# One chain of five columns in place of two reciprocal-root chains per tile, in both phases of a decoder step

## The chip, the core and the metric

The kernel runs on one NeuronCore of a Trainium2 chip. Its engines run side by side and meet through semaphores: TensorE (PE in the rows; PEld its weight loads, PEq its sequencer), VectorE (DVE), ScalarE (ACT), GpSimd (POOL) and SyncE (SP; SPq its DMA queue). The metric is the device time of one launch in microseconds (us); the median of several runs is compared, and lower is better.

## The reference, cut to what matters

One layer of a hybrid decoder. A prompt of 2048 rows behind 16 learned rows, and 8 sample rows with 64 cached pages of 128 keys each, are normed, projected, run through two groups of heads, projected back and normed again:

```python
def rms_norm(x, w):
    y = x * lax.rsqrt(jnp.mean(x * x, axis=-1, keepdims=True) + EPS)
    return y * w
...
xn = rms_norm(h, norm_w)                         # root per row of x
proj = xn @ w_in                                 # 8 groups of 512 columns
# four attention heads: softmax(Q1 K1) V - lam * softmax(Q2 K2) V
o_att = rms_norm(diff_attention(...), subln_w)   # root per row and head
y_att = o_att * silu(gate_att)
# four recurrent heads: S_t = diag(f_t) S_{t-1} + (1 - f_t) i_t, o_t = S_t^T q_t
o_rec = rms_norm(o_rec, hgrn_norm_w)             # root per row and head
y_rec = o_rec * silu(gate_rec)
h = h + concat(y_rec, y_att) @ w_out
y = rms_norm(h, final_norm_w)                    # root per row of h
```

## The kernel before

Every engine has its own list of instructions, written out by hand; what couples the lists are the waits in them. The rows are cut into 16 tiles of 128. There are two phases.

**Phase A** (0 to about 1060 us) is the attention group. A loop runs over the tiles t = 0 to 15 and in each over four heads. Beside head h of tile t the engines do pieces of the projections of tile t + 1 (TensorE's `filler`, ScalarE's `filler_a` and `filler_b`), and VectorE does the sample rows' key products: eight slots of two cached pages (`key_slot`, L1374 and L1379), fed by a two-place ring that SyncE fills. Tiles 0 to 7 have their scores in one piece, tiles 8 to 15 in two. In each head VectorE takes the row maximum (`row_max`), ScalarE the exponents, VectorE joins the two softmaxes (`join`), TensorE turns the result (L465) and multiplies it by V (`values`, L480).

Two roots fall to VectorE in every tile of phase A. `norm_a(t-1)` runs in head 0 of tile t: two instructions, the ten dependent ones of `newton` on four columns, and four multiplications into `oh`; then the semaphore `normed` rises. TensorE's `values(t,0,0,0)` waits for it, since it writes over PO, which norm_a reads. `chain_x(t+2)` runs at the end of head 2: one instruction and the same ten on one column, from `ssx`, the sum of squares of the rows of x of tile t + 2. ScalarE makes that sum in `square_a`, in head 2 ahead of `v_out`. `scale_x(t+2)` uses the root in head 3. ScalarE's `k_out` (L1017) empties PSUM after the first of the four projections of tile t + 1; in tiles 1 to 7 this projection stands in one piece ahead of the first turn of head 0. SyncE loads x (`next_x`) behind the first two key loads of a tile.

**Phase B** (about 1080 to 2100 us) is the recurrent group and the output projection, `b_tile(t)` for t = 0 to 15, and then a tail for the last 24 rows. VectorE again has eight key slots per tile. `head_norm` is at the tile's head (four columns, ten dependent instructions), `final_norm(t-1)` at its end (one column, ten more, and one multiplication over 1024 columns, L1765), which frees the rows for their store by GpSimd. Tiles 0, 4, 8 and 12 and the tail open a new sample: `d_front` and `d_back` pass small results to and fro between VectorE and TensorE.

Each of these dependent instructions passes through `link`, which waits for its own semaphore before the next.

Of the kernel before, what the change touches and what calls it, by code (L numbers as in the profile page):

```python
# [14 lines left out]
P = 128  # L15
D = 1024
# [142 lines left out]
def build(nc, x_prompt, x_sample, cache_k, cache_v, state_hgrn, page_table, meta_tokens, norm_w, w_in, w_out,  # L159
# [23 lines left out]
    with ExitStack() as ctx:  # L183
# [29 lines left out]
        xT = sb("xT", [P, DC, P])  # L213
        gw = sb("gw", [P, 2, G])
        ssx = sb("ssx", [P, 2])
        rsb = sb("rsb", [P, 3, 4])
        rsx = sb("rsx", [P, 2])

        qX = sb("qX", [P, G])
# [770 lines left out]
        def _(act):  # L990
# [10 lines left out]
            def square_a(i):  # L1001

                act.wait_ge(ax_in, 32 * i)
                act.activation(squares(i) if i > 2 else squares(1), xbuf[:, :], ACT.Square, accum_out=ssx[:, 0:1]).then_inc(a_ss, 1)

            def x_out_a(j):
                act.wait_ge(pw_full, pw.done(("xa", j)))
# [89 lines left out]
            def filler_b(t, h):  # L1097

                j = t + 1
                if h == 0 and t % 4 == 0:  # L1100
                    a_exponent(t // 4)
                    stage_p(t, t // 4)
                elif h == 0 and len(cuts(t)) == 2 and j < NT:
                    kT_out(j)
                elif h == 1 and j < NT:
                    q_out(j)
                    if t % 4 == 0:
                        kT_out(j)
                elif h == 2:
                    need(act, normed, t)  # L1110
                    if j + 1 < NT:
                        square_a(j + 2)
                    if j < NT:
                        v_out(j)
                elif h == 3 and j < NT:
                    qT_out(j)
                    gate_out(j)
                    if j + 1 < NT:
                        x_out_a(j + 1)
# [215 lines left out]
        def _(ve):  # L1335
# [15 lines left out]
                link(ve.tensor_scalar(xh, ss, inv_n, EPS, ALU.mult, ALU.add))  # L1351
                newton(dst, xh, t)

            rs = rsb[:, 0, :]

            def chain_x(j):
                ve.wait_ge(a_ss, j + 2)
# [2 lines left out]
            def scale_x(j):  # L1360
                ve.wait_ge(pw_full, pw.done(("qT", j - 1)))
                ve.wait_ge(k_st, 32 + 16 * j)
                ve.scalar_tensor_tensor(out=U[:, :], in0=xbuf[:, :], scalar=rsx[:, 0:1], in1=normw[:, :],
                                        op0=ALU.mult, op1=ALU.mult).then_inc(a_xn, 1)

            def per_head(dst, w4, rows=P):
# [64 lines left out]
            def norm_a(t):  # L1431

                ve.wait_ge(sq_done, H * (t + 1))
                xh = rsb[:, 1, :]
                link(ve.scalar_tensor_tensor(out=e4[:, :], in0=s1[:, t % 2, :, 0], scalar=EPS, in1=s1[:, t % 2, :, 0],
                                             op0=ALU.mult, op1=ALU.mult))
                link(ve.scalar_tensor_tensor(out=xh, in0=ssO[:, t % 2, :], scalar=1.0 / P, in1=e4[:, :], op0=ALU.mult, op1=ALU.add))
                newton(rs, xh, rsb[:, 2, :])
                if t:
                    ve.wait_ge(y_st, 16 * t)  # L1440
                else:
                    ve.wait_ge(k_st, 32)
                for h in range(H):
                    a = slice(h * P, (h + 1) * P)
                    last = ve.scalar_tensor_tensor(out=oh[:, a], in0=PO[:, a], scalar=rs[:, h:h + 1], in1=gw[:, t % 2, a],
                                                   op0=ALU.mult, op1=ALU.mult)
                last.then_inc(normed, 1)
# [145 lines left out]
            for t in range(NT):  # L1593
                g = t // 4
                opens = t % 4 == 0
                two = len(cuts(t)) == 2
                for h in range(H):
                    s = 2 * h
                    after_h = (t, h + 1, 0) if h + 1 < H else (t + 1, 0, 0) if t + 1 < NT else None
                    if opens:  # L1600
                        if h == 0:
                            d_query(g)
                            if g:
                                d_max(g)
                                a_max_all(g)
                        elif h == 1:
                            a_close(g)
                        elif h == 2 and g:
                            a_close_out(g)
                            d_sum(g)  # L1610
                    if two:
                        row_max(t, h, 1)
                        if h == 3:
                            if t + 2 < NT:
                                scale_x(t + 2)
                            if opens:
                                a_weights(g)
                        elif h == 0 and opens:
                            a_query_out(g)
                            a_subtract(g)  # L1620
                        else:
                            key_products(t, s, g)
                        weights(t, h)
                        join(t, h, 0)
                        join(t, h, 1)
                        if h == 0:
                            norm_a(t - 1)
                        if h == 3:
                            gate_a(t + 1)
                        elif h == 0 and opens:  # L1630
                            key_slot(t, s, g)
                        else:
                            key_sums(t, s, g)
                        if h < 3:
                            key_slot(t, s + 1, g)
                    else:
                        if not (opens and h == 0):
                            key_slot(t, s, g)
                        weights(t, h)
                        join(t, h, 0)  # L1640
                        if h == 0 and opens:
                            a_query_out(g)
                            a_subtract(g)
                            key_slot(t, s, g)
                        if h == 0 and t:
                            norm_a(t - 1)
                        if h == 3:
                            scale_x(t + 2)
                            if opens:
                                a_weights(g)  # L1650
                            gate_a(t + 1)
                        else:
                            key_slot(t, s + 1, g)
                    if h == 2 and t + 2 < NT:
                        chain_x(t + 2)
                    if after_h:
                        row_max(*after_h)
                    if h == 3:
                        if two:
                            key_slot(t, s, g)  # L1660
                        key_slot(t, s + 1, g)
# [21 lines left out]
                link(ve.scalar_tensor_tensor(out=dst, in0=dst, scalar=1.0, in1=z, op0=ALU.add, op1=ALU.mult))  # L1683
                per_head(dst, w4, rows).then_inc(g_ev, 1)

            def head_norm(out, src, src_ready, value, gates, r4, after, rows=P, inc=True):
                ve.wait_ge(src_ready, value)
                rsqrt(r4, ssR4[0:rows, :], 1.0 / P)
                for h in range(H):
                    last = ve.scalar_tensor_tensor(out=out[:, h * P:(h + 1) * P], in0=src[:, h * P:(h + 1) * P],  # L1690
                                                   scalar=r4[:, h:h + 1], in1=gates[:, h * P:(h + 1) * P],
# [67 lines left out]
                hv = hbuf[0:rows, :].rearrange("p (a n) -> p a n", a=2)  # L1759
                ve.tensor_tensor(hv, hv, PS[0:rows, 0:2, :], ALU.add).then_inc(h_add, 1)  # L1760

            def final_norm(t, rows=P):
                ve.wait_ge(ssH, t + 1)
                rsqrt(rs[0:rows, 0:1], ssx[0:rows, 1:2], 1.0 / D)
                ve.scalar_tensor_tensor(out=hbuf[0:rows, :], in0=hbuf[0:rows, :], scalar=rs[0:rows, 0:1], in1=fw[0:rows, :],  # L1765
                                        op0=ALU.mult, op1=ALU.mult).then_inc(y_out, 1)

            def b_tile(t, g, first=False):
# [13 lines left out]
                    ve.wait_ge(m_made, 43)  # L1782
                key_slot(it, 0, g)
                if not first:
                    head_norm(ycat[:, 0:G], PO[:, :], ssR, t, gwB, rs, yB)
                ve.wait_ge(proj, 4 * n + 1)
                ve.tensor_copy(U[:, G:D], PS[:, 1, :]).then_inc(k_ev, 1)
                if opening:
# [55 lines left out]
                                                   in1=PS[:, SU_BANK, a], op0=ALU.mult, op1=ALU.add)  # L1844
                last.then_inc(s_upd, 1)
                key_slot(it, 7, g)
                if not first:
                    final_norm(t - 1)

            for g in range(4, 8):  # L1850
                b_tile(4 * (g - 4), g, first=(g == 4))
# [2 lines left out]

            d_front(8)
            n = NT
            head_norm(ycat[:, 0:G], PO[:, :], ssR, NT, gwB, rs, yB)
            ve.wait_ge(proj, 4 * n + 1)
            for j in range(4):
                last = ve.tensor_copy(U[0:TR, G + j * P:G + (j + 1) * P], PS[32 * j:32 * j + TR, 1, 0:P])  # L1860
# [84 lines left out]
        def _(pool):  # L1945
# [136 lines left out]
            for t in range(1, NT - 1):  # L2082
                pool.wait_ge(y_tr, 2 * t + 2)
                pool.dma_start(ycat[:, G:D], y_att_dram[t + 1]).then_inc(ya_load, 16)
                pool.wait_ge(y_out, t + 1)
                pool.dma_start(yp[t * P - 16:t * P, :], hbuf[0:16, :]).then_inc(yb_st, 16)
                pool.dma_start(yp[t * P:t * P + 112, :], hbuf[16:P, :]).then_inc(yb_st, 16)
                pool.wait_ge(yb_st, t * 32 + 16)
                load_x(pool, hbuf, hx_load, t + 1)
            pool.wait_ge(k_used, after(8 * 2 * NT, TWO_FREE))  # L2090
            tail_quad(pool, mybir.EngineType.Pool, 1)
            for q in (3, 5, 7):
                pool.wait_ge(proj, 4 * NT + 1 + q // 2)
                tail_quad(pool, mybir.EngineType.Pool, q)
# [13 lines left out]
        def _(sp):  # L2108
# [41 lines left out]
                load_x(sp, xbuf, ax_in, it + 2)  # L2150

            with sp.Fori(0, 4) as it:
                slots(it, ORDER_K, lambda: next_x(it))
            with sp.Fori(4, NT - 2) as it:
                slots(it, ORDER_K, lambda: next_x(it))

            slots(NT - 2, ORDER_K)

# [113 lines left out]
```

## Time and profile before

| | |
|---|---|
| device time, three runs | 2187.20, 2190.04, 2196.93 us; median 2190.04 |
| span of the profiled execution | 2182.9 us |
| its own time | one of those three, not marked; it lies 4.3 to 14.0 us above the span |
| mean granted clock of TensorE | 0.950 of full |
| TensorE matmuls, weight loads | busy 90% and 55% of the span |
| VectorE, ScalarE, GpSimd | busy 74%, 24% and 10% |
| DMA | mean 163 GB/s |

The span runs from the first to the last instruction. Matmul time is modelled and runs over at its ends, so 90% is no measure of how far TensorE is from its peak. What counts for this change is where TensorE stands still and who ends its waits.

### The profile page before, as it was taken

What the parts mean: (1) busy time and instruction counts of PE and PEld (TensorE: products, weight loads), DVE (VectorE), ACT (ScalarE), POOL (GpSimd) and SP (SyncE); (2) the same over time, 40 slices, a digit from 0 to 9 for tenths busy, and PEclk for the clock granted to TensorE, in tenths of its full rate; (3) what the DMA queues carried; (4) which work ended last, traced back from release to release, by engine and by line L of the source; (5) the groups of instructions that cost most, each with busy time, mean ns of one, the idle gap of its engine ahead of it and who ended that gap; (6) DMA issues with size and microseconds to landing.
All of it is one profiled execution on the core that took longest, in us unless ns stands there. A gap on an engine that the chain in (4) does not pass through costs nothing.

```text
span 2182.9 us, 31864 instructions
## 1 busy us (share of the span) xinstructions
PE 1966.8 (90%) x9722; PEld 1208.4 (55%) x9722; DVE 1623.6 (74%) x3480; ACT 520.2 (24%) x1290; POOL 228.4 (10%) x443
## 2 busy tenths in 40 slices
PE   7899899997988898896879999899989999999987
PEld 4445455544544445453546776666657776666543
DVE  3688777776777777877577886888788886888753
ACT  2233333332433244343201111111111111111110
POOL 1000121111111111111210000000000000000020
PEclk9899999989999899997879999999999999999978
DMA  6354456534434334454444553555545553555563
GB/s 228 113 169 156 161 199 200 188 116 156 158 126 147 118 112 145 160 204 160 149 156 150 187 181 104 190 187 179 169 140 181 177 188 98 189 188 171 187 226 121
DMA packets 165760, 356.56 MB, mean 163 GB/s; under 512 B 21040, under 2 KB 25920, under 8 KB 165600
## 3 DMA queue, kind: packets, MB, share of 16 engines
q1 hardware_dynamic: 131536, 240.41, 33.6%
q0 software_dynamic: 34064, 114.19, 15.3%
q8 instruction: 79, 1.29, 0.2%
q14 instruction: 81, 0.66, 0.1%
HBM read 322.52 MB, written 32.00 MB: 162 GB/s over the span
## 4 chain that ended last, share of the span: by engine, by line
PE 35%; DVE 8%; DMA 5%; SPq 2%; issue 2%; ACT 1%; DVEq 0%; ACTq 0%
PE PS L752 18%; PE PS L836 6%; DMA Vt<-in_cache_v_dram 3%; PE PD L512 3%; DVE Kt L1374 2%; DMA Kt<-in_cache_k_dram 2%; DVE sc L1379 2%; SPq L2117 1%; PE PS L873 1%; PE PO L893 1%; PE PS L953 1%; PE PO L894 1%; PE PS L899 1%; PE PS L911 1%; PE PT L767 1%
## 5 line engine op out<-in xcount | busy, mean ns | idle before, releaser
L411 PE MATMUL PT<-W,xT 128*128 128x512 f32 x960 | 441.1, 608 | 1.2 <-ACT xT L1013 1.1
L1374 DVE TENSOR_TENSOR Kt<-Kt,qb 128x1024 f32<-128x1024 f32 x256 | 312.0, 1219 | 42.7 <-DMA Kt<-in_cache_k_dram 42.1
L1379 DVE TENSOR_REDUCE sc<-Kt 128x16 f32<-128x1024 f32 x256 | 312.1, 1219 | 8.0
L752 PE MATMUL PS<-W,normw 128*128 128x256 f32 x1024 | 307.7, 382 | 0.0
L411 PEld LDWEIGHTS PT<-W,xT 128*128 128x128 f32 x960 | 181.2, 197 | 197.3 <-issue 195.3
L836 PE MATMUL PS<-region 128*128 128x512 f32 x512 | 233.7, 599 | 3.6 <-ACT region L1241 3.4
L752 PEld LDWEIGHTS PS<-W,normw 128*128 128x128 f32 x1024 | 196.9, 192 | 27.5
L1050 ACT ACTIVATE Pr<-PS,negm 128x512 f32<-128x512 f32 (+7 forms) x192 | 165.3, 864 | 176.3 <-DVE negm L1393 159.0
L480 PE MATMUL PO<-region,PTs 128*128 128x128 f32 x1088 | 150.8, 290 | 27.5 <-issue 26.6
L480 PEld LDWEIGHTS PO<-region,PTs 128*128 128x128 f32 x1088 | 139.8, 203 | 46.3 <-issue 34.1
L456 PE MATMUL PS<-region,Q 64*128 64x512 f32 (+3 forms) x640 | 152.8, 590 | 11.3 <-ACT Pr L1050 11.3
L512 PE MATMUL PD<-Vt,pst 128*8 128x512 f32 x912 | 125.1, 621 | 38.4 <-DMA Vt<-in_cache_v_dram 38.4
L752 PE MATMUL PS<-W,xbuf 128*128 128x256 f32 x512 | 157.4, 390 | 0.8 <-DVE oX L1675 0.8
L1395 DVE TENSOR_REDUCE negm<-PS 128x1 f32<-128x640 f32 (+3 forms) x64 | 65.4, 1021 | 121.9 <-PE PS L456 121.9
L752 PE MATMUL PS<-W,xT 128*128 128x256 f32 x512 | 152.3, 379 | 0.0
L836 PEld LDWEIGHTS PS<-region 128*128 128x128 f32 x512 | 92.9, 191 | 99.0 <-issue 92.9
L1974 POOL DMA_DIRECT2D Vt<-in_cache_v_dram x192 | 103.5, 539 | 362.9 <-PE PD L512 289.3
L1067 ACT ACTIVATE PTs<-PT 128x512 f32<-128x512 f32 (+3 forms) x160 | 85.1, 532 | 209.2 <-PE PT L465 205.7
L465 PEld LDWEIGHTS PT<-ident,Pr 128*128 128x128 f32 x544 | 64.2, 147 | 122.2 <-issue 106.7
L1393 DVE TENSOR_REDUCE negm<-PS 128x1 f32<-128x1024 f32 (+7 forms) x128 | 103.6, 851 | 25.4 <-PE PS L456 24.6
L465 PE MATMUL PT<-ident,Pr 128*128 128x128 f32 x544 | 97.0, 297 | 24.3 <-DVE Pr L1426 21.0
L752 PEld LDWEIGHTS PS<-W,xbuf 128*128 128x128 f32 x512 | 97.1, 195 | 20.9 <-issue 6.8
(378 smaller groups left out, 2329.7 us busy)
## 6 DMA issues: line engine op xcount, KB each, us to landing
Kt<-in_cache_k_dram SPq DMA_DIRECT2D x512, 256.0 KB, 3.3
Vt<-in_cache_v_dram SPq DMA_DIRECT2D x264, 256.0 KB, 3.5
Vt<-in_cache_v_dram POOLq DMA_DIRECT2D x192, 256.0 KB, 4.0
W<-in_w_in_dram SPq DMA_DIRECT2D x4, 2048.0 KB, 19.2
xT_scratch<-xT POOLq DMA_DIRECT2D x16, 512.0 KB, 6.2
W<-in_w_in_dram POOLq DMA_DIRECT2D x4, 2048.0 KB, 9.9
region<-in_x_prompt_dram POOLq DMA_DIRECT2D x16, 448.0 KB, 4.0
out_dram<-region POOLq DMA_DIRECT2D x16, 448.0 KB, 3.9
```

What stands on the lines that cost most here:

```text
L411: mm = pe.matmul(Pj, xT[:, c, :], W[:, b, c, :], start=(c == 0), stop=(c == DC - 1))
L456: mm = pe.matmul(PS[:, 2 * s + a, 0:n], Q[rows, h, :], KT[rows, h, first + o:first + o + n], start=not ends, stop=True, skip_group_check=ends)
L465: mm = pe.transpose(Pw[:, u:u + P], Pr[:, PLACE[t, h, c][0], o + u:o + u + P], ident[:, :])
L480: mm = pe.matmul(PO[:, h * P:(h + 1) * P], PTs[:, n % 2, u * P:(u + 1) * P], V[:, k + u, h * P:(h + 1) * P], start=(k + u == 0), stop=(k + ...
L512: mm = pe.matmul(PD[32 * j:32 * j + HC, :], pst[:, (2 * s + j) * HC:(2 * s + j + 1) * HC], ring[:, j // 2, j % 2, :], start=False, stop=Fa ...
L752: mm = pe.matmul(PS[:, BANK[b], a], rowsx, W[:, b, c, a], start=(c == 0 and a.start == 0), stop=(c == DC - 1), skip_group_check=True)
L836: mm = pe.matmul(PS[0:rows, b, :], yTs[:, c, 0:rows], Wo[:, c, b * G:(b + 1) * G], start=(c == 0), stop=(c == DC - 1))
L1050: act.activation(Pr[:, PLACE[t, h, c][s], 0:w], pair(s, w), ACT.Exp, bias=negm[:, h % 2, c, s:s + 1], accum_out=total).then_inc(p_done, 1)
L1374: link(ve.tensor_tensor(kp, kp, qb[:, :].unsqueeze(1).to_broadcast([P, 2, G]), ALU.mult))
L1379: ve.tensor_reduce(sc[:, g % 2, bass.ds(r16, 2), :].rearrange("p a c -> p (a c)"), kp.rearrange("p a (c d) -> p (a c) d", d=64), X, ALU.ad ...
L1393: ve.tensor_reduce(m, pair(s, w), X, ALU.max, negate=True).then_inc(m_done, 1)
L1974: pool.dma_start(Vt[:, u // 2, u % 2, :], vc[bass.ds(page, 1), :, :].rearrange("a t n -> t (a n)")).then_inc(va_load[u // 2], 16)
```

## The change

In phase A the root of x is no longer a chain of its own: norm_a(t) puts the sum of squares of x into a fifth column and runs `newton` over five. For this the square of x must be there earlier: from tile 1 on `square_a` stands in `filler_b` of head 0 and writes its product into `oh` in place of the gate buffer, and SyncE loads x behind the first key load of a tile, not the second. In phase B `both_roots(t)` makes the four roots of head_norm and the one of final_norm(t-2) in one chain at the head of tile t; the large multiplication of final_norm(t-2) follows head_norm's four there, and no longer ends the tile before. GpSimd issues one load of the tail ahead of the wait that has become later. Some chains stay apart: x of tiles 1 and 2, norm_a from tile 13 on, head_norm of tile 1 and all norms of the tail after its first.

```diff
-        rsb = sb("rsb", [P, 3, 4])
+        rsb = sb("rsb", [P, 3, 5])
...
             def square_a(i):
                 act.wait_ge(ax_in, 32 * i)
-                act.activation(squares(i) if i > 2 else squares(1), xbuf[:, :], ACT.Square, accum_out=ssx[:, 0:1]).then_inc(a_ss, 1)
+                act.activation(oh[:, :].bitcast(BF16) if i > 3 else squares(1), xbuf[:, :], ACT.Square,
+                               accum_out=ssx[:, 0:1]).then_inc(a_ss, 1)
...
             def filler_b(t, h):
                 j = t + 1
+                if h == 0 and t and j + 1 < NT:
+                    if t > 1:
+                        act.wait_ge(y_st, 16 * (t - 1))
+                    else:
+                        act.wait_ge(k_st, 32)
+                    square_a(j + 2)
...
                 elif h == 2:
                     need(act, normed, t)
-                    if j + 1 < NT:
-                        square_a(j + 2)
+                    if t == 0:
+                        square_a(3)
...
             def norm_a(t):
...
-                newton(rs, xh, rsb[:, 2, :])
+                n = 4
+                if t + 3 < NT:
+                    ve.wait_ge(a_ss, t + 5)
+                    link(ve.tensor_scalar(rsb[:, 1, 4:5], ssx[:, 0:1], 1.0 / D, EPS, ALU.mult, ALU.add))
+                    n = 5
+                newton(rsb[:, 0, 0:n], rsb[:, 1, 0:n], rsb[:, 2, 0:n])
...
-                    if h == 2 and t + 2 < NT:
-                        chain_x(t + 2)
+                    if h == 2 and t == 0:
+                        chain_x(2)
...
+            def both_roots(t):
+                ve.wait_ge(ssR, t)
+                link(ve.tensor_scalar(rsb[:, 1, 0:4], ssR4, 1.0 / P, EPS, ALU.mult, ALU.add))
+                ve.wait_ge(ssH, t - 1)
+                link(ve.tensor_scalar(rsb[:, 1, 4:5], ssx[:, 1:2], 1.0 / D, EPS, ALU.mult, ALU.add))
+                newton(rsb[:, 0, :], rsb[:, 1, :], rsb[:, 2, :])
...
+            def norm_pair(t):
+                if t > 1:
+                    both_roots(t)
+                head_norm(ycat[:, 0:G], PO[:, :], ssR, t, gwB, rs, yB, P, t == 1)
+                if t > 1:
+                    final_norm(t - 2, P, rsb[:, 0, 4:5])
...
                 key_slot(it, 0, g)
                 if not first:
-                    head_norm(ycat[:, 0:G], PO[:, :], ssR, t, gwB, rs, yB)
+                    norm_pair(t)
...
                 key_slot(it, 7, g)
-                if not first:
-                    final_norm(t - 1)
...
                 pool.dma_start(ycat[:, G:D], y_att_dram[t + 1]).then_inc(ya_load, 16)
+                if t == NT - 2:
+                    pool.wait_ge(k_used, after(8 * 2 * NT, TWO_FREE))
+                    tail_quad(pool, mybir.EngineType.Pool, 1)
                 pool.wait_ge(y_out, t + 1)
...
             with sp.Fori(0, 4) as it:
-                slots(it, ORDER_K, lambda: next_x(it))
+                slots(it, ORDER_K, lambda: next_x(it), 1)
```

VectorE holds 280 instructions fewer than before: in 28 of the pairs ten of the twenty-two go. The order of the instructions shows three places. The first is ScalarE in head 0 of tile 2, before: L1017 is k_out, L1067 the copy of the turned scores, L1050 the exponents, L1071 a square of PO.

```order
L1017 ACTIVATE U<-PT 128x512 [waits pj_full]
L1067 ACTIVATE PTs<-PT 128x384 [waits pv_done,pw_full]
L1050 ACTIVATE Pr,s<-PS,negm 128x384 [waits m_done] x2
L1071 ACTIVATE junk,ssO<-PO 128x128 [waits pv_done]
L1034 ACTIVATE region<-PT 128x4x128 [waits pw_full]
```

The same place in the changed kernel, whose lines are numbered one higher:

```order
L1018 ACTIVATE U<-PT 128x512 [waits pj_full]
L1004 ACTIVATE oh,ssx<-xbuf 128x1024 [waits ax_in,y_st]
L1068 ACTIVATE PTs<-PT 128x384 [waits pv_done,pw_full]
L1051 ACTIVATE Pr,s<-PS,negm 128x384 [waits m_done] x2
L1072 ACTIVATE junk,ssO<-PO 128x128 [waits pv_done]
```

The square of x now stands between k_out and the copy that TensorE waits for. The second place is VectorE's norm_a in head 0 of the same tile, after the change; before, the third row was not there and the rows under it read 128x4 and did not hang on `a_ss`.

```order
L1437 SCALAR_TENSOR_TENSOR Pr<-Pr,wt 128x384 [waits dve]
L1443 SCALAR_TENSOR_TENSOR e<-s 128x4 [waits sq_done]
L1445 SCALAR_TENSOR_TENSOR rsb<-ssO,e 128x4 [waits dve]
L1449 TENSOR_SCALAR rsb<-ssx 128x1 [waits a_ss,dve]
L1347 TENSOR_SCALAR rsb<-rsb 128x5 [waits dve]
L1349 SCALAR_TENSOR_TENSOR rsb<-rsb 128x5 [waits dve]
```

So the chain of norm_a(t-1) now waits for ScalarE's square in the same head. The third place is VectorE at the head of tile 4 of phase B, before: the end of the four-column chain, the four multiplications, the copy of the keys, and the first two instructions of d_back.

```order
L1344 SCALAR_TENSOR_TENSOR rsb<-rsb 128x4 [waits dve]
L1690 SCALAR_TENSOR_TENSOR region<-PO,rsb,gw 128x128 [waits dve]
L1690 SCALAR_TENSOR_TENSOR region<-PO,rsb,gw 128x128 x3
L1787 COPY U<-PS 128x512 [waits proj]
L1511 TENSOR_REDUCE psums<-sc 128x8 [waits d_exp]
L1512 COPY srep<-psums 128x4x8 [waits dve]
```

And in the changed kernel:

```order
L1351 SCALAR_TENSOR_TENSOR rsb<-rsb 128x5 [waits dve]
L1712 SCALAR_TENSOR_TENSOR region<-PO,rsb,gw 128x128 [waits dve]
L1712 SCALAR_TENSOR_TENSOR region<-PO,rsb,gw 128x128 x3
L1797 SCALAR_TENSOR_TENSOR region<-region,rsb 128x1024
L1819 COPY U<-PS 128x512 [waits proj]
L1524 TENSOR_REDUCE psums<-sc 128x8 [waits d_exp]
L1525 COPY srep<-psums 128x4x8 [waits dve]
```

The multiplication over 1024 columns has moved from the end of the tile before to a place ahead of the copy and of d_back.

## Rows read from the trace of the kernel before

**Rows 1.** The page, part 1: busy time, share of the span, instructions.

```profile
PE 1966.8 (90%) x9722; PEld 1208.4 (55%) x9722; DVE 1623.6 (74%) x3480; ACT 520.2 (24%) x1290; POOL 228.4 (10%) x443
```

**Rows 2.** Windows: PE, PEld, DVE, ACT, POOL busy, PEclk, DMA share, GB/s.

```profile
618.31:633.22 14.91, 14.91 (x72) 7.75 (x71) 11.55 (x20) 6.55 (x16) 2.14 (x4) 1.00 0.41 143
872.84:891.82 18.98, 16.66 (x88) 9.40 (x87) 15.10 (x32) 8.32 (x19) 2.69 (x5) 1.00 0.35 126
952.87:970.36 17.49, 17.22 (x91) 9.73 (x90) 12.64 (x21) 7.90 (x17) 3.58 (x6) 1.00 0.67 244
```

**Rows 3.** Timeline, PE, ends of head 2: start, us, what, [idle before <-releaser].

```profile
574.54 0.29 PE L451 MATMUL PS<-causal,identb 128*128 128x128 bf16 x2 [1.91 <-ACT Pr L1050]
...
716.82 0.29 PE L451 MATMUL PS<-causal,identb 128*128 128x128 bf16 x2 [2.09 <-ACT Pr L1050]
...
886.07 0.28 PE L451 MATMUL PS<-causal,identb 128*128 128x128 bf16 x2 [2.32 <-ACT Pr L1050]
...
964.12 0.28 PE L451 MATMUL PS<-causal,identb 128*128 128x128 bf16 x2 [0.27 <-ACT Pr L1050]
```

**Rows 4.** Timeline, DVE, tile 10, head 2: chain_x and the row maximum.

```profile
639.64 0.14 DVE L1351 TENSOR_SCALAR rsb<-ssx 128x1 f32<-128x1 f32 x1
...
641.75 0.69 DVE L1393 TENSOR_REDUCE negm<-PS 128x1 f32<-128x512 f32 x1
```

**Rows 5.** Timeline, ACT, tile 10, head 2: the square of x.

```profile
632.84 1.05 ACT L1004 ACTIVATE gw<-xbuf 128x1024 bf16<-128x1024 f32 x1
633.78 0.20 ACT L1004 ACTIVATION_READ_ACCUMULATOR gw<-xbuf 128x1 f32 x1
```

**Rows 6.** Timelines, head 0 of tile 1: k_out, copy, norm_a's products, values.

```profile
112.51 0.60 ACT L1017 ACTIVATE U<-PT 128x512 f32<-128x512 f32 x1 [6.12 <-PE PT L411]
113.01 0.38 ACT L1067 ACTIVATE PTs<-PT 128x256 f32<-128x256 f32 x1
...
112.65 1.13 DVE L1445 SCALAR_TENSOR_TENSOR oh<-PO,rsb,gw 128x128 f32<-128x128 f32 x4
...
113.88 0.68 PE L480 MATMUL PO<-region,PTs 128*128 128x128 f32 x4 [0.44 <-ACT PTs L1067]
```

**Rows 7.** Timelines, head 0 of tiles 2, 4, 7, 11: k_out and values.

```profile
149.51 0.60 ACT L1017 ACTIVATE U<-PT 128x512 f32<-128x512 f32 x1 [5.90 <-PE PT L411]
...
151.78 0.91 PE L480 MATMUL PO<-region,PTs 128*128 128x128 f32 x6 [1.03 <-issue]
...
239.88 2.48 PE L480 MATMUL PO<-region,PTs 128*128 128x128 f32 x10 [3.53 <-issue]
...
394.86 0.60 ACT L1017 ACTIVATE U<-PT 128x512 f32<-128x512 f32 x1 [5.25 <-PE PT L411]
...
398.83 1.34 PE L480 MATMUL PO<-region,PTs 128*128 128x128 f32 x10
...
677.17 2.04 PE L480 MATMUL PO<-region,PTs 128*128 128x128 f32 x8 [2.95 <-issue]
```

**Rows 8.** Windows of 10 us behind waits of 3.53 and 2.65 us; PEclk third last.

```profile
239.88:249.88 10.00, 10.00 (x29) 5.84 (x30) 9.59 (x11) 2.02 (x7) 0.54 (x1) 0.83 0.27 91
1619.62:1629.62 10.00, 10.00 (x44) 4.69 (x44) 7.35 (x19) 0.00 (x0) 0.00 (x0) 1.00 0.63 220
```

**Rows 9.** Timelines, tile 5: loads of cached values, and their first use.

```profile
299.07 1.16 POOL L1974 DMA_DIRECT2D Vt<-in_cache_v_dram  x2 [2.57 <-issue]
...
306.66 1.04 PE L512 MATMUL PD<-Vt,pst 128*8 128x512 f32 x8
```

**Rows 10.** Timelines, opening tile 4 of phase B: final_norm's product, TensorE's waits.

```profile
1330.44 1.28 DVE L1765 SCALAR_TENSOR_TENSOR region<-region,rsb 128x1024 f32<-128x1024 f32 x1
...
1332.17 1.12 PE L775 MATMUL PT<-tmpD,ones 24*128 24x512 f32 x2 [0.40 <-DVE tmpD L1462]
...
1354.70 0.38 PE L793 MATMUL PT<-ones,srep 128*128 128x1 f32 x2 [2.70 <-DVE srep L1512]
```

**Rows 11.** Timeline, PE, the tail's opening.

```profile
2066.07 0.38 PE L785 MATMUL PT<-ident,mpart 128*8 128x128 f32 x1 [4.47 <-DVE mpart L1493]
```

**Rows 12.** Timeline, DVE, tile 6 of phase B, key slot 6.

```profile
1488.90 1.23 DVE L1374 TENSOR_TENSOR Kt<-Kt,qb 128x1024 f32<-128x1024 f32 x1 [1.72 <-DMA Kt<-in_cache_k_dram]
```

More of the change, by code:

```diff
@@ L1352, in rsqrt @@
                 newton(dst, xh, t)
-            rs = rsb[:, 0, :]
+            rs = rsb[:, 0, 0:4]
             def chain_x(j):
@@ L1362, in scale_x @@
                 ve.wait_ge(k_st, 32 + 16 * j)
-                ve.scalar_tensor_tensor(out=U[:, :], in0=xbuf[:, :], scalar=rsx[:, 0:1], in1=normw[:, :],
+                root = rsx[:, 0:1] if j <= 2 else rsb[:, 0, 4:5]
+                ve.scalar_tensor_tensor(out=U[:, :], in0=xbuf[:, :], scalar=root, in1=normw[:, :],
                                         op0=ALU.mult, op1=ALU.mult).then_inc(a_xn, 1)
@@ L1433, in norm_a @@
                 ve.wait_ge(sq_done, H * (t + 1))
-                xh = rsb[:, 1, :]
+                xh = rsb[:, 1, 0:4]
                 link(ve.scalar_tensor_tensor(out=e4[:, :], in0=s1[:, t % 2, :, 0], scalar=EPS, in1=s1[:, t % 2, :, 0],
@@ L1684, in gate, with head_norm @@
                 per_head(dst, w4, rows).then_inc(g_ev, 1)
-            def head_norm(out, src, src_ready, value, gates, r4, after, rows=P, inc=True):
-                ve.wait_ge(src_ready, value)
-                rsqrt(r4, ssR4[0:rows, :], 1.0 / P)
+            def both_roots(t):
[4 more added lines that the diff above has]
+                newton(rsb[:, 0, :], rsb[:, 1, :], rsb[:, 2, :])
+            def head_norm(out, src, src_ready, value, gates, r4, after, rows=P, roots=True):
+                if roots:
+                    ve.wait_ge(src_ready, value)
+                    rsqrt(r4, ssR4[0:rows, :], 1.0 / P)
                 for h in range(H):
@@ L1760, in add_residual, with final_norm @@
                 ve.tensor_tensor(hv, hv, PS[0:rows, 0:2, :], ALU.add).then_inc(h_add, 1)
[L1762 to L1765, printed above, removed]
+            def norm_pair(t):
[4 more added lines that the diff above has]
+                    final_norm(t - 2, P, rsb[:, 0, 4:5])
+            def final_norm(t, rows=P, root=None):
+                if root is None:
+                    ve.wait_ge(ssH, t + 1)
+                    root = rs[0:rows, 0:1]
+                    rsqrt(root, ssx[0:rows, 1:2], 1.0 / D)
+                ve.scalar_tensor_tensor(out=hbuf[0:rows, :], in0=hbuf[0:rows, :], scalar=root, in1=fw[0:rows, :],
                                         op0=ALU.mult, op1=ALU.mult).then_inc(y_out, 1)
@@ L1856, in _ @@
             n = NT
-            head_norm(ycat[:, 0:G], PO[:, :], ssR, NT, gwB, rs, yB)
+            norm_pair(NT)
             ve.wait_ge(proj, 4 * n + 1)
@@ L2089, in _ @@
                 load_x(pool, hbuf, hx_load, t + 1)
-            pool.wait_ge(k_used, after(8 * 2 * NT, TWO_FREE))
-            tail_quad(pool, mybir.EngineType.Pool, 1)
             for q in (3, 5, 7):
@@ L2152, in _ @@
             with sp.Fori(0, 4) as it:
-                slots(it, ORDER_K, lambda: next_x(it))
+                slots(it, ORDER_K, lambda: next_x(it), 1)
             with sp.Fori(4, NT - 2) as it:
-                slots(it, ORDER_K, lambda: next_x(it))
+                slots(it, ORDER_K, lambda: next_x(it), 1)
             slots(NT - 2, ORDER_K)
```

## The prediction

> **What bounds the kernel now.** The page first. VectorE is busy 74% of the span and TensorE's weight loads 55% [rows 1]; neither number says what one piece is worth, so I read windows. Head 1 of tile 10 lasts 14.91 us and TensorE is busy for all of it: nothing taken from VectorE helps there. Head 2 of tile 13 lasts 18.98 with TensorE busy for 16.66, with a chain for x in it. Head 2 of tile 14 has no chain for x and more to multiply, yet lasts 17.49 with 17.22 busy [rows 2]. TensorE's timeline says the same: at the end of head 2 it stands 1.91 to 2.32 us in tiles 9, 11 and 13 (tile 10 alike), but 0.27 in tile 14 [rows 3]. So TensorE is the bound nearly everywhere, and VectorE's chain reaches it only at the end of head 2 in two-piece tiles. The other places where TensorE stands still are head 0, where `values` waits for `normed` [rows 7], and the openings of phase B and the tail [rows 10, 11].
>
> **What is removed.** A chain for x takes from 639.64 to 641.75: 2.11 us for eleven instructions, 0.19 each, and the row maximum behind it is what TensorE waits for through the exponents [rows 4]. Of the four pairs in the two-piece tiles 9, 10, 11 and 13 the gain is the wait, up to 2.11: 1.91 + 2.0 + 2.09 + 2.11 = **-8.1**. Tiles 8 and 12 open a sample and I count nothing there (their loads of values come late anyway; what this is worth if they don't is up to 2.1 each). In one-piece tiles 1 to 7 TensorE has no wait at the end of head 2, so I count **0**; if VectorE was on the path after all, it is up to 2.1 in each (a rival below).
>
> **What it costs in head 0, one-piece tiles.** Here the order of the kernel decides. norm_a(t-1) must now wait for the square of x, and ScalarE makes that square only behind k_out, since it stands behind it in its list. In tile 1 k_out starts at 112.51 and ScalarE's next instruction 0.50 later; norm_a's last product ends at 112.65 + 1.13 = 113.78, and `values` starts at 113.88, 0.10 behind [rows 6]. The square lasts from 632.84 to 633.98, 1.14 [rows 5]. So in the changed kernel, counted from k_out's start: 0.50 + 1.14 = 1.64 for the square, then the fifth column's own instruction and the ten of the chain, 2.11, then the products, 1.13: `normed` at 4.88, `values` at 4.98. It is compared with the time from k_out to `values` now: 1.37 in tile 1 [rows 6], 2.27 in tile 2 and 3.97 in tile 7 [rows 7]. The shifts are 3.6, 2.7 and 1.0. Tile 3 I take like tile 2 (2.7), tiles 5 and 6 between 2 and 7 (1.6 and 1.3). Sum **+12.9**. Nothing hides it: TensorE's next work in its list stands behind `values`, and no later wait of these heads gives it back. Tile 4 opens a sample and already waits 3.53 there [rows 7], because its norm_a is late for another reason: **+0.2**, one instruction. The bounds are 0 (the square would be in time) and 7 x 3.6 = 25.
>
> **The clock.** A longer wait can cost twice. In the 10 us behind the 3.53 wait the granted clock is 0.83, between the levels of 2.4 and 1.2 GHz, and 10 x 0.17 = 1.7 us are lost; but behind a wait of 2.65 for a load, in phase B, it stays at 1.00 [rows 8]. The new waits are 0.44 + 3.6 = 4.0 in tile 1 and 1.03 + 2.7 = 3.7 in tile 2 [rows 6, 7], tile 3 alike; those in tiles 5 to 7 stay under 2. So three dips, 3 x 1.7 = **+5.1**, with 0 and 10 as ends. The Trainium skill, "TensorE: Matmul & The Clock Gate", section "What's actually happening", says the array is throttled by default and only activity releases it, so that an idle engine drops from 2.4 to 1.2 GHz. It speaks against this change; the trace agrees behind the first wait and not behind the second. By the rule the sum below stands; with no price on the clock at all, the three dips here and the two that I take away below go from it, 5.1 - 3.4 = 1.7 less.
>
> **Other things in phase A.** The same price once more with the other sign: the dip behind tile 11's wait of 2.09 [rows 3] goes, **-1.7**. In tiles 8 to 13 the square stands behind the exponents and lands in time, but norm_a is one instruction longer, and `values` waits for it (2.95 in tile 11 [rows 7]): 6 x 0.19 = **+1.2**. In tile 5 GpSimd's store of y waits for `normed`, and the loads of cached values behind it, issued at 299.07, are used at 306.66, 7.6 later [rows 9]. Their issue moves by 3.6 like `normed`, their use by 1.6, so 5.6 are left; the loads' own time isn't in the rows. Between 0 (5.6 is enough) and 2.0 (all 7.6 are needed) I take **+1.0**. The earlier load of x, one key load sooner, has slack on both sides; if it holds back a key load, VectorE waits for that, under a TensorE that is the bound: 0.
>
> **Phase B.** In the twelve tiles without an opening TensorE is the bound and VectorE has its idle time in waits for keys, such as 1.72 in tile 6 [rows 12]: ten instructions fewer make this wait longer, **0**. What returns if VectorE is on the path is 1.9 each (a rival). In the openings at tiles 4, 8 and 12, the product of final_norm, 1.28, no longer stands ahead of d_front: TensorE's 0.40 goes. But it stands now, with the fifth column's instruction, ahead of the copy and of d_back, and there TensorE already waits 2.70 for `srep` [rows 10]: -0.40 + 1.28 + 0.19 = +1.1, three times **+3.2**. In the tail TensorE waits 4.47 for d_front's maxima [rows 11], behind final_norm(15), chain and product; both leave that place, -2.11 - 1.28 = -3.4, and return ahead of d_back, 1.28 + 0.19 = +1.5: **-1.9**. A wait of 1.1 no longer costs the clock: **-1.7**.
>
> **Sum.** 12.9 + 0.2 + 5.1 - 8.1 - 1.7 + 1.2 + 1.0 + 3.2 - 1.9 - 1.7 = **+10.2**. The span goes from 2182.9 to 2193.1. The profiled run's own time is one of three and not marked, so I put the difference on the median: 2190.04 + 10.2 = **2200.2**, 0.47% more. Some 0.5%, 11 us, is about what a measurement of this kernel can tell from no change.
>
> **Rivals.**
> - *The new stalls come, but the clock doesn't fall behind them.* For it speaks the second window of [rows 8]; against it, that the first is the same kind of wait, for norm_a. 10.2 - 5.1 = +5.1: 2195. Chance 0.25.
> - *Not slower: the removed chain counts in one-piece tiles too.* One mechanism: in heads 2 and 3 of the seven tiles 1 to 7 VectorE, not TensorE, would set the step, so the 2.11 come back inside the tile that lost 1.0 to 3.6 in its head 0. 7 x 2.11 = 14.8, so -4.6: 2185. It decides from five tiles on (10.6). Against it: TensorE has no wait there, and the full window of [rows 2]. Chance 0.12.
> - *VectorE is the bound everywhere.* Twenty-eight pairs lose ten instructions each, 28 x 1.9 = -53: 2137. 74% against 55% speaks for it [rows 1], the full window [rows 2] against it. Chance 0.03. The Trainium skill, "Perfetto Trace Analysis", section "Identifying the Most-Contended Engine", says that the engine with the highest occupancy is the bottleneck, TensorE judged by its weight loads: by this rule it would be this case. The trace of head 1 disagrees.
> - *More is late than that.* The loads of tile 5 need all of the 7.6 and dips follow in tiles 5 to 7 as well, or the clock stays down for 20 us in tiles 1 to 3: 1.0 + 5.1 more, twice that if both: +16 to +21, 2206 to 2211. Chance 0.10.
> - The forecast: 0.50.
>
> **How the numbers follow.** The likeliest case by itself spans 2195 to 2206: the three interpolated shifts, 0 to 2 of the loads, and one dip more or less. The range must take in the second case (2195 with its own 4 either way), most of the third's upper half and half of the last: 2190 to 2210, which leaves out some 0.18. Faster by over 0.5% (below 2179): the VectorE case and a lucky third, 0.07. Slower by over 0.5% (above 2201): 0.45 of the forecast's half plus the last case and a little of the second, about 0.40. Within: 0.53.
>
> **What would show each step.** The wait of `values` in head 0 of tiles 1, 2 and 3 grows to about 4 us, that of tile 7 to 1, and the instruction before it on VectorE waits for the square; if these waits are as before, the main term is wrong. The granted clock behind them reads near 0.83. TensorE's waits at the end of head 2 of tiles 9, 10, 11 and 13 fall to that of tile 14. In the openings the wait for `srep` is 4.1 instead of 2.70, and in the tail the wait for the maxima near 1. The forecast is wrong if tile 1 to 7 don't become longer by what head 0 stands still (TensorE wasn't the bound there), or if phase B's plain tiles change at all.

## The result, and the profile after

The changed kernel takes 2204.65 us (median of 8 runs, 2198.8 to 2214.93), the kernel before 2190.45 (8 runs): 14.2 us more. The ratio is 1.0066, with an interval of 1.0044 to 1.0087. The profiled execution has a span of 2203.1, against 2182.9 before, so the two traces differ by 20.2. Some 6 us of that are luck of the earlier trace, by an estimate: in every run here whose profiled execution has its own time on record, this lies 1.6 us above the span (2204.74 for this one, close to its kernel's median). 2182.9 + 1.6 would be 2184.5, which is 6 below the median of 2190.45, and below all three times in the table ahead, so that the execution profiled then was probably none of those three.

The page, part 1, of the changed kernel (columns as in [rows 1]):

```profile
PE 1974.7 (90%) x9722; PEld 1211.6 (55%) x9722; DVE 1582.2 (72%) x3200; ACT 520.8 (24%) x1290; POOL 228.7 (10%) x443
```

VectorE does 41 us less work in 280 fewer instructions, and the kernel is slower. The next view is VectorE's new instruction in `norm_a`, the fifth column's, from the view of waits:

```profile
L1449 DVE TENSOR_SCALAR rsb<-ssx x13: 153/154/155, 114.4 to 859.6; 128x1 f32<-128x1 f32 x13
its engine sat idle before it (us, times) until:
  ACT oh L1004: 20.0, 6
```

It stands in 13 tiles, and in six of them VectorE waits for the square of x, 20.0 us in all. Tile 1 shows how. First ScalarE's timeline of the changed kernel, then VectorE's:

```profile
112.66 0.60 ACT L1018 ACTIVATE U<-PT 128x512 f32<-128x512 f32 x1 [6.12 <-PE PT L411]
113.16 1.05 ACT L1004 ACTIVATE oh<-xbuf 128x1024 bf16<-128x1024 f32 x1
114.10 0.19 ACT L1004 ACTIVATION_READ_ACCUMULATOR oh<-xbuf 128x1 f32 x1
114.20 0.37 ACT L1068 ACTIVATE PTs<-PT 128x256 f32<-128x256 f32 x1
```

```profile
114.40 0.15 DVE L1449 TENSOR_SCALAR rsb<-ssx 128x1 f32<-128x1 f32 x1 [3.60 <-ACT oh L1004]
...
116.59 1.13 DVE L1458 SCALAR_TENSOR_TENSOR oh<-PO,rsb,gw 128x128 f32<-128x128 f32 x4
```

ScalarE stands 6.12 us idle, does k_out and only then the square that it could have done in that time. VectorE waits 3.60 for it, and the products end at 117.72 instead of 113.78 [rows 6]. TensorE's timeline in phase A of the changed kernel, at `values` in head 0 of tiles 1 to 7 and at the first use of the cached values in tiles 5 to 7:

```profile
117.82 1.19 PE L480 MATMUL PO<-region,PTs 128*128 128x128 f32 x4 [4.23 <-issue]
...
161.66 1.62 PE L480 MATMUL PO<-region,PTs 128*128 128x128 f32 x6 [3.91 <-issue]
...
205.57 1.82 PE L480 MATMUL PO<-region,PTs 128*128 128x128 f32 x8 [3.58 <-issue]
...
256.05 1.58 PE L480 MATMUL PO<-region,PTs 128*128 128x128 f32 x10 [2.16 <-issue]
...
317.37 1.58 PE L480 MATMUL PO<-region,PTs 128*128 128x128 f32 x12 [1.64 <-issue]
327.33 1.04 PE L512 MATMUL PD<-Vt,pst 128*8 128x512 f32 x8 [1.08 <-DMA Vt<-in_cache_v_dram]
...
369.45 1.80 PE L480 MATMUL PO<-region,PTs 128*128 128x128 f32 x14 [1.33 <-ACT PTs L1068]
379.73 1.04 PE L512 MATMUL PD<-Vt,pst 128*8 128x512 f32 x8 [1.18 <-DMA Vt<-in_cache_v_dram]
...
423.50 1.69 PE L480 MATMUL PO<-region,PTs 128*128 128x128 f32 x13 [1.01 <-ACT PTs L1068]
433.50 1.04 PE L512 MATMUL PD<-Vt,pst 128*8 128x512 f32 x8 [0.67 <-DMA Vt<-in_cache_v_dram]
...
699.62 2.05 PE L480 MATMUL PO<-region,PTs 128*128 128x128 f32 x8 [1.86 <-issue]
```

The starts of `values`, set against [rows 6, 7], give the course of the loss: +3.9 in tile 1, +9.9 in tile 2, +16.2 in tile 4, +24.7 in tile 7 (423.50 against 398.83), then +22.5 in tile 11 (tile 7's row shows 13 of its 16 products). At `values` of tile 3, which [rows 7] leave out, the kernel before has this row:

```profile
191.27 1.13 PE L480 MATMUL PO<-region,PTs 128*128 128x128 f32 x8 [0.72 <-issue]
```

The clock is in the windows of 10 us behind the first three waits (columns as in [rows 2]), first of the kernel before, then of the changed one:

```profile
113.88:123.88 10.00, 10.00 (x38) 5.37 (x39) 9.15 (x13) 3.18 (x12) 0.60 (x2) 1.00 0.39 128
151.78:161.78 10.00, 10.00 (x40) 5.46 (x41) 9.25 (x12) 2.96 (x9) 0.54 (x1) 1.00 0.38 114
191.27:201.27 10.00, 10.00 (x39) 5.25 (x39) 9.20 (x11) 3.28 (x9) 0.54 (x1) 1.00 0.39 125
```

```profile
117.82:127.82 10.00, 10.00 (x23) 5.27 (x24) 8.39 (x11) 1.77 (x7) 0.54 (x1) 0.70 0.32 106
161.66:171.66 10.00, 10.00 (x31) 5.84 (x31) 8.80 (x11) 2.18 (x8) 0.54 (x1) 0.84 0.29 94
205.57:215.57 10.00, 10.00 (x29) 5.82 (x30) 9.19 (x11) 2.19 (x7) 0.54 (x1) 0.83 0.33 99
```

In the two-piece tiles the other half of the change works. Head 2 of tile 13 lasts 16.85 instead of 18.98 [rows 2], and at its end TensorE waits 0.20 instead of 2.32 [rows 3]. First the window, then two rows of TensorE's timeline, the ends of head 2 in tiles 13 and 14:

```profile
892.66:909.51 16.85, 16.66 (x88) 9.40 (x87) 13.35 (x21) 7.67 (x17) 2.70 (x5) 1.00 0.41 142
```

```profile
903.77 0.28 PE L451 MATMUL PS<-causal,identb 128*128 128x128 bf16 x2 [0.20 <-ACT Pr L1051]
...
981.80 0.28 PE L451 MATMUL PS<-causal,identb 128*128 128x128 bf16 x2 [0.27 <-ACT Pr L1051]
```

The second stands 17.7 later than before, where `values` of tile 7 stood 24.7 later, so tiles 8 to 14 gave back 7 us. In phase B TensorE's timeline answers to [rows 10, 11], at the first opening and in the tail:

```profile
1374.21 0.59 PE L793 MATMUL PT<-ones,srep 128*128 128x1 f32 x2 [4.11 <-DVE srep L1525]
...
2087.60 0.27 PE L785 MATMUL PT<-ident,mpart 128*8 128x128 f32 x1 [1.15 <-DVE mpart L1506]
2098.84 0.59 PE L793 MATMUL PT<-ones,srep 128*128 128x1 f32 x2 [4.98 <-DVE srep L1525]
```

The wait for `srep` grew from 2.70 to 4.11, and the one for the maxima in the tail shrank from 4.47 to 1.15.

### The profile page after: what moved, and what is told of

Read it like the earlier page. It is cut to its first block, busy times and chain, and to the rows that moved or that the text cites. A ratio compares the mean times of both kernels' runs of the same rounds, so it can differ in the third digit from the quotient of the medians.

```text
span 2203.1 us, 31612 instructions
## 1 busy us (share of the span) xinstructions
PE 1974.7 (90%) x9722; PEld 1211.6 (55%) x9722; DVE 1582.2 (72%) x3200; ACT 520.8 (24%) x1290; POOL 228.7 (10%) x443
## 4 chain that ended last, share of the span: by engine, by line
PE 35%; DVE 8%; DMA 5%; SPq 2%; issue 2%; ACT 0%; DVEq 0%; ACTq 0%
PE PS L752 19%; PE PS L836 5%; DMA Vt<-in_cache_v_dram 3%; PE PD L512 3%; DMA Kt<-in_cache_k_dram 2%; DVE Kt L1382 2%; DVE sc L1387 1%; SPq L2148 1%; PE PS L873 1%; PE PS L953 1%; PE PO L893 1%; PE PO L894 1%; PE PS L899 1%; PE PS L911 1%; PE PT L767 1%
```

## The experiments

Six kernels were timed in five rounds, the two of experiments 5 and 6 ran once. The kernel before, run beside them, had a median of 2189.86 us with the first four and 2197.01 with the last four, on another chip; so only ratios are compared between the two groups.

**1. Phase B's part alone.** Phase A is the one of before:

```diff
-                if h == 0 and t and j + 1 < NT:
...
                 elif h == 2:
-                    if t == 0:
-                        square_a(3)
+                    if j + 1 < NT:
+                        square_a(j + 2)
...
-                if t + 3 < NT:
+                if False:
...
-                    if h == 2 and t == 0:
-                        chain_x(2)
+                    if h == 2 and t + 2 < NT:
+                        chain_x(t + 2)
```

> Phase A as before, phase B as in the changed kernel. If the loss is the late square of x in head 0 of the one-piece tiles (theory 1), nothing of it is left: the openings cost 1.1 to 3 each, the tail gives back 2 to 3, so 2190 to 2194, within 0.2% of before. If a good part comes from phase B, the product ahead of d_back and the key loads (theory 2), 2196 or more.

Measured 2190.36, ratio 1.0002 (0.9984 to 1.0019). Theory 1 stands: phase B carries none of the loss that could be told from nothing; the interval is some 4 us either way. In its trace the waits are those of the changed kernel (4.11 for `srep`, 1.14 for the maxima), so losses and gain about cancel.

**2. Phase A's part alone.** Phase B is the one of before, GpSimd's list too:

```diff
-                    norm_pair(t)
+                    head_norm(ycat[:, 0:G], PO[:, :], ssR, t, gwB, rs, yB)
...
                 key_slot(it, 7, g)
+                if not first:
+                    final_norm(t - 1)
```

> Phase A as in the changed kernel, phase B as before. Theory 1: all of the loss, 15 to 19 us: 2205 to 2209, and phase A ends about 19 later than before. Theory 2: less than half of it, under 2198.

Measured 2206.21, ratio 1.0074 (1.0052 to 1.0097): all of the loss, as theory 1 has it. In its trace the first opening's `srep` comes at 1374.94, 20.2 later than in [rows 10].

**3. Joined in two-piece tiles alone.** Tiles 1 to 7 and phase B are those of before; the cut shows the conditions against the changed kernel:

```diff
-                if h == 0 and t and j + 1 < NT:
+                if h == 0 and t > 7 and j + 1 < NT:
...
-                if t + 3 < NT:
+                if t > 6 and t + 3 < NT:
...
-                    if h == 2 and t == 0:
-                        chain_x(2)
+                    if h == 2 and t < 8:
+                        chain_x(t + 2)
```

> The roots are joined from tile 8 of phase A on only; tiles 1 to 7 and phase B as before. Theory 1: the gain at the end of head 2 in tiles 9, 10, 11 and 13 stands alone, 7 to 9 us: 2181 to 2183. If that gain is only TensorE catching up after the delays of tiles 1 to 7 (rival), it is not there without them: 2190.

Measured 2183.52, half a microsecond above the expected 2181 to 2183, ratio 0.9964 (0.9949 to 0.9979), 7.9 us faster than before. The gain is there without any delay ahead of it, so it is no catching up. Against experiment 2 it leaves 24 us as the price of joining in the one-piece tiles (1.0074 - 0.9964 = 0.0110 of 2190).

**4. The square ahead of k_out.** All of the change stays, but ScalarE's order in tiles 1 to 7:

```diff
             def filler_a(t, h):
                     if h == 0:
+                        if 0 < t < 8:
...
+                            square_a(j + 2)
                         k_out(j)
...
-                if h == 0 and t and j + 1 < NT:
...
+                if h == 0 and t > 7 and j + 1 < NT:
```

> The changed kernel, but in tiles 1 to 7 the square of x stands ahead of k_out on ScalarE, where it waits 5 to 6 us for TensorE anyway; x is still loaded behind the first key load. Theory 1: values of head 0 starts as before but for 0.2, and tiles 1 to 7 lose their 25 us: 2179 to 2183, faster than before. If the earlier load of x or the longer chain is the cause (rival), 2200 or more. If the square is then held by the load of x, which lands late, the wait for normed is still over 2 us in some tiles: 2185 to 2195.

Measured 2183.47, half a microsecond above theory 1's range, ratio 0.9977 (0.9959 to 0.9994), against 1.0066 for the changed kernel: some 19 us come back by moving one instruction of ScalarE by one place in seven tiles. Its timelines show both: ScalarE does the square in its idle time, and `values` waits little longer than before. First ScalarE, then TensorE:

```profile
109.57 1.06 ACT L1004 ACTIVATE oh<-xbuf 128x1024 bf16<-128x1024 f32 x1 [1.64 <-DMA xbuf<-in_x_prompt_dram]
110.53 0.19 ACT L1004 ACTIVATION_READ_ACCUMULATOR oh<-xbuf 128x1 f32 x1
114.05 0.60 ACT L1018 ACTIVATE U<-PT 128x512 f32<-128x512 f32 x1 [3.33 <-PE PT L411]
```

```profile
116.28 0.68 PE L480 MATMUL PO<-region,PTs 128*128 128x128 f32 x4 [1.30 <-issue]
...
154.47 0.91 PE L480 MATMUL PO<-region,PTs 128*128 128x128 f32 x6 [1.25 <-issue]
...
194.16 1.13 PE L480 MATMUL PO<-region,PTs 128*128 128x128 f32 x8 [0.93 <-issue]
```

Behind all three the granted clock over 10 us reads 1.00. From tile 1 to 2 and from 2 to 3 the start of `values` moves by 0.29 and 0.20 against before, the one instruction that I had priced; the 2.40 in tile 1 come from ahead of it (in experiment 1's trace, with phase A as before, this `values` starts at 116.05, 2.2 later than in [rows 6]). The expectation's third case isn't there: the square waits 1.64 for x in tile 1 and is still in time. The waits for cached values in tiles 5 to 7 (1.08, 1.18 and 0.67) are gone as well, so they too hung on the late `normed`.

**5 and 6. The late chain by itself.** The kernel before, with useless dependent instructions in tiles 1, 2 and 3, in one kernel 8, 18, 8 of them and in the other 18, 8, 18:

```diff
+                for _ in range({1: 8, 2: 18, 3: 8}.get(t + 1, 0)):
+                    link(ve.tensor_scalar(e4[:, :], e4[:, :], 1.0, None, ALU.mult))
                 newton(rs, xh, rsb[:, 2, :])
```

> The kernel before, with useless dependent instructions of 0.2 us ahead of norm_a's chain: 8 in tile 1, 18 in tile 2, 8 in tile 3; nothing else moves, the square and x stay where they were. Theory 1 (late normed is the whole cost, and a long wait also costs the clock): values waits 2.0, 4.6 and 2.3 us; tile 2 becomes 3.6 longer and loses 1.7 to 3 more at a granted clock of 0.7 to 0.85 in the 10 us behind, tiles 1 and 3 become 1.6 longer and lose little more. Rival (the granted clock fell for another cause, such as the earlier load of x): the windows behind all three waits stay at 1.00 and the shifts are 1.6, 3.6 and 1.6.

> The same with 18, 8 and 18. Theory 1: waits of 4.0, 2.6 and 4.3 us, shifts of 3.6, 1.6, 3.6 and a lowered clock behind the first and the third, 0.7 to 0.85, 1.7 to 3 us each: together some 12 to 14. Rival: 8.8 and a clock of 1.00.

One run each: 2200.3 and 2202.04, where the kernel before has a median of 2197.01 and runs from 2186.87 to 2207.73. A single time against that spread neither shows nor denies the 12 to 14 us expected of the second. What counts is in the traces. TensorE's timeline and the windows behind the waits, of the kernel with 8, 18, 8:

```profile
114.73 0.68 PE L480 MATMUL PO<-region,PTs 128*128 128x128 f32 x4 [2.07 <-issue]
...
158.01 1.62 PE L480 MATMUL PO<-region,PTs 128*128 128x128 f32 x6 [4.70 <-issue]
...
201.80 1.13 PE L480 MATMUL PO<-region,PTs 128*128 128x128 f32 x8 [2.35 <-issue]
```

```profile
114.73:124.73 10.00, 10.00 (x30) 4.89 (x30) 8.40 (x11) 2.04 (x8) 0.54 (x1) 0.83 0.29 91
158.01:168.01 10.00, 10.00 (x25) 5.64 (x26) 8.79 (x11) 1.98 (x7) 0.54 (x1) 0.73 0.28 95
201.80:211.80 10.00, 10.00 (x39) 5.25 (x39) 9.19 (x11) 3.28 (x9) 0.54 (x1) 1.00 0.33 97
```

And of the kernel with 18, 8, 18:

```profile
117.59 1.19 PE L480 MATMUL PO<-region,PTs 128*128 128x128 f32 x4 [4.12 <-issue]
...
160.03 0.91 PE L480 MATMUL PO<-region,PTs 128*128 128x128 f32 x6 [2.66 <-issue]
...
204.98 1.66 PE L480 MATMUL PO<-region,PTs 128*128 128x128 f32 x8 [4.50 <-issue]
```

```profile
117.59:127.59 10.00, 10.00 (x23) 5.37 (x24) 8.39 (x11) 1.77 (x7) 0.54 (x1) 0.71 0.31 101
160.03:170.03 10.00, 10.00 (x29) 5.18 (x30) 8.79 (x11) 2.05 (x8) 0.54 (x1) 0.83 0.31 92
204.98:214.98 10.00, 10.00 (x29) 5.66 (x30) 9.20 (x11) 2.20 (x7) 0.54 (x1) 0.83 0.29 95
```

The waits are as expected (2.07, 4.70, 2.35 for 2.0, 4.6, 2.3, and 4.12, 2.66, 4.50 for 4.0, 2.6, 4.3), and the granted clock falls with nothing moved but the delay: the rival for the clock is out. Where I was wrong is the short waits. Theory 1 left their clock high, but behind 2.07 and 2.66 it reads 0.83, and behind 2.35 it reads 1.00.

These rows give the price. From `values` of tile 1 to that of tile 2 the second kernel loses 4.54 us against before (160.03 - 151.78 less 117.59 - 113.88). The wait in tile 2 grew by 2.66 - 1.03 = 1.63, and the window's clock of 0.71 costs 10 x 0.29 = 2.9: together 4.53. From tile 1 to 2 the first kernel loses 5.38: 4.70 - 1.03 = 3.67 and 10 x 0.17 = 1.7, together 5.37. The changed kernel loses 5.94 there: 3.91 - 1.03 = 2.88 and 10 x 0.30 = 3.0, together 5.88. From tile 2 to 3 the first, the second and the changed kernel lose 4.30, 5.46 and 4.42, and the same working from the wait (0.72 before) and the clock gives 4.33, 5.48 and 4.46. So each late `normed` costs its wait and, beside it, what the clock takes in the ten microseconds behind.

**7. Both places mended.** As experiment 4, and in phase B the large multiplication stands behind the copy of the keys and d_back:

```diff
...
-                if t > 1:
-                    final_norm(t - 2, P, rsb[:, 0, 4:5])
...
                 if opening:
                     d_back(g)
+                if t > 1:
+                    final_norm(t - 2, P, rsb[:, 0, 4:5])
                 key_slot(it, 1, g)
...
             d_back(8)
+            final_norm(NT - 2, P, rsb[:, 0, 4:5])
```

> Roots joined as in the change, but the square of x ahead of k_out in tiles 1 to 7, and in phase B the multiplication over 1024 columns behind the copy of the keys and d_back. Theory 1: against the run with the square alone mended, 1.3 less in each of three openings and in the tail, 5 us: 2176 to 2181. If the product then holds up the key slots or GpSimd's store instead (rival), 2183 or more.

Measured 2185.52 where the kernel before has 2197.01: ratio 0.9946 (0.9926 to 0.9966), 11.8 us faster. The expectation's bounds were for the first chip; the ratio on its 2190 is 2178, in theory 1's range and below the rival's. In its trace, TensorE at the second opening and in the tail:

```profile
1606.67 0.59 PE L793 MATMUL PT<-ones,srep 128*128 128x1 f32 x2 [2.91 <-DVE srep L1528]
...
2070.45 0.29 PE L785 MATMUL PT<-ident,mpart 128*8 128x128 f32 x1 [1.15 <-DVE mpart L1509]
2082.03 0.59 PE L793 MATMUL PT<-ones,srep 128*128 128x1 f32 x2 [3.81 <-DVE srep L1528]
```

The waits for `srep` are back at 2.91, the 0.2 above before being the fifth column's instruction, and the tail keeps its gain. Against experiment 4 (0.9977) the step is 0.0031 or 7 us, but the intervals overlap, and the two were not timed side by side; the rows show 1.2 to 1.3 at each opening and 1.2 in the tail, the 5 that I expected.

**8. Two-piece tiles alone, with phase B mended.** Experiment 3's phase A and experiment 7's phase B:

```diff
-                if t + 3 < NT:
+                if t > 6 and t + 3 < NT:
...
                     d_back(g)
+                if t > 1:
+                    final_norm(t - 2, P, rsb[:, 0, 4:5])
```

> Joined from tile 8 of phase A on only, and phase B with the multiplication behind the copy and d_back. 7 to 8 from phase A and 2 to 4 from phase B: 2178 to 2182. If phase B gives nothing even so, it is 2183, as with phase A's part alone.

Measured 2186.18, ratio 0.9958 (0.9941 to 0.9975), 9.2 us faster, which on 2190 is 2181, within the expected range. That lies within the interval of experiment 7 and near experiment 3 (0.9964), so what phase B adds to experiment 3 can't be told from nothing here.

## Why the prediction was right, point by point

The forecast was 2200.2 and the measurement 2204.65. In ratio it was 1.0047 against 1.0066, within the range and with the right sign; "within 0.5%" had got the larger chance, and the measured ratio lies just past that bound. The size was short for a reason: the misses below are nearly all on one side. With the sizes that the runs show, the sum is 13.5 for the waits of `values` in tiles 1 to 7 (12.9 forecast), 0.2 for tile 4, 6.3 of clock (5.1), 2.9 of loads (1.0), -7.9 for the two-piece tiles (-8.6) and 0 for phase B (-0.4): 15.0, near the 14.2 measured.

- **The square behind k_out.** Right, in mechanism and, in tiles 1 to 3, in size. I had `values` at 4.98 from k_out's start; in tile 1 it is 117.82 - 112.66 = 5.16. The waits of 4.0, 3.7 and 3.7 were 4.23, 3.91 and 3.58. Experiment 4 shows that it is ScalarE's order, not the longer chain or the earlier x. Tiles 5, 6 and 7 wait 1.64, 1.33 and 1.01, for 1.6, 1.3 and 1.0. Tile 4's `values` waits less than before, 2.16 for 3.53, since TensorE itself comes to it later; from tile 3 to 4 its start moves by 1.87, which is tile 3's dip of 1.7 and the forecast 0.2.
- **The clock.** Right that it falls behind all three, 5.1 forecast; the windows give 3.0 + 1.6 + 1.7 = 6.3, since the first is at 0.70 and not 0.83. Experiments 5 and 6 show that it is the wait that does it, for nothing else moved there. That a dip needs a wait as long as those was wrong; the rival in which the clock stays up is out. The low clock that the last rival added isn't there either: behind the waits of tiles 5 to 7 the windows of 10 us read 1.00, and in tiles 1 to 3 the clock is back at 1.00 in the ten behind those.
- **Loads of cached values.** The step that was too small. I had 1.0 in tile 5, and it is 1.08; but the same order stands in tiles 6 and 7, where GpSimd also waits for `normed` ahead of its loads, and they cost 1.18 and 0.67. I had read one tile where three repeat. This is the part of the last rival that came, in three tiles and at half its price.
- **Tiles 8 to 13.** Forecast -8.1 - 1.7 + 1.2 = -8.6. The traces give -7.0 from tile 7 to 14, experiment 3 gives -7.9 in the median. The four waits are gone, but the clock takes some of it back: tile 9, from `values` to `values`, lasts 68.04 where it lasted 68.25, although its wait of 1.91 is gone, and its mean granted clock reads 0.94 where it read 0.97. In experiment 4 the clock of tile 9 reads 1.00 and it lasts 66.39. That the -1.7 for clock returned is not shown.
- **Zero in head 2 of one-piece tiles.** Right. The rival of the other side needed the chain's 2.1 us back in five tiles or more, and even with the square mended (experiment 4) the kernel gains 5.0 us. If the chain had counted there, it would be the 7.9 of experiment 3 and another 14.8.
- **Phase B.** Openings +3.2 and tail -1.9 - 1.7 forecast, so about 0; experiment 1 has a ratio of 1.0002. The wait for `srep` was to be 4.1 and is 4.11; the one of the tail was to be near 1 and is 1.15. The clock of phase B was not priced well. Behind `srep` of the three openings it reads 0.71, 0.66 and 0.68 over 10 us, for 0.83, 0.70 and 0.72 before, and I had put nothing there; but experiment 8, with waits of only 2.9, reads 0.66, 0.71 and 0.66, so this can't be put down to the longer wait. Behind the tail's maxima it reads 0.96 for 0.83, but 0.83 in experiments 7 and 8, with the same wait of 1.15: the -1.7 taken there is not shown either.
- **VectorE as the bound.** Out. The rule of the Trainium skill, "Perfetto Trace Analysis", section "Identifying the Most-Contended Engine", would have named VectorE by its 74%; 41 us of its work went, and the time rose by 14.

The sum in the trace is 20.2, and 14.2 in the medians. The difference isn't a mechanism of the change as far as the runs show. From `srep` of the first opening to that of the second, the kernel before takes 244.6 in its trace and the changed one 248.2, which looks like a loss in the plain tiles of phase B, the sign of error that I had named. But the kernels of experiments 2, 3, 5 and 6, whose phase B is the one of before, take 248.7, 246.2, 249.2 and 249.1: the trace of before was lucky there, by 2 to 5 us. In the changed kernel this stretch has a wait of 2.96 for keys in tile 6 (1.72 in [rows 12]), in experiment 1 it has other such waits, of up to 2.20, and takes 248.8. Tile 4 of phase A is the second such place, from `values` to `values` 58.0 before and 61.3 in the changed kernel: its wait for cached values is 2.79 and 4.30, but it is also 4.47 in experiment 5, where the square and x are as before. I leave open what sets these waits.

## What to carry to other kernels

Joining two dependent chains saves instructions, but the joined chain can't start before the later of its inputs is there, and even the earlier of its users waits for its end. Look up both: here ten instructions, 1.9 us, were saved on an engine with room, and in tiles 1 to 3 TensorE paid 2.9 to 3.8 us in a head plus 1.6 to 3.0 of clock. And before giving up such a change, look whether the late input can be made in idle time of its own engine: one place earlier in ScalarE's list turned +0.66% into -0.23%, and with the multiplication moved as well into -0.54%, though the second step can't be told from nothing by itself.

## What the hardware showed that was not expected

Behind a wait of TensorE of 2.07 us the granted clock was 0.83 over ten microseconds, behind 2.35 it was 1.00, and behind 2.66 it was 0.83 again: the length of the wait alone doesn't tell whether the clock falls from 2.4 towards 1.2 GHz. In the six waits of 3.58 to 4.70 us shown above it fell each time, to 0.70 to 0.84 over the ten microseconds, which cost 1.6 to 3.0 us. That is no bound for other places: in phase B of the kernel before, TensorE waits 3.52 us for cached values at 1866.40, and over the next ten the clock reads 1.00. The Trainium skill, "TensorE: Matmul & The Clock Gate", section "What's actually happening", says that the activity monitor's window runs freely and doesn't start with the work. That would fit nearly equal waits with different effects, but no run here shows where such a window begins.
